# Fixed TensorE order for the value projection of a prefix, and other edits, in a hybrid decoder layer on eight cores

## The chip, the cores and the metric

One Trainium2 chip; the program runs on 8 of its NeuronCores, one copy on each. The metric is the device time in microseconds (us) of the slowest core. PE is TensorE, PEld its weight loads, ACT ScalarE, DVE VectorE, POOL GpSimd, SP SyncE. SPq, ACTq and POOLq are the queues that these engines issue transfers from.

## What is computed

One decoder layer on a prompt of 4 x 2048 tokens (16 learned tokens in front of each) and on 128 single-token samples, model width 2048, hidden width 5632. The input projection has 6144 columns: q, f, i and an output gate for 8 heads of a gated linear recurrence, and value and gate for a convolution module.

```python
z = _rmsnorm(h, g_mix) @ w_in                    # q, f, i, og | ga, gb
fgate = lb + (1.0 - lb) * jax.nn.sigmoid(f)      # k = 1 - fgate, v = i
# S_t = diag(f_t) S_{t-1} + k_t v_t^T ;  o_t = S_t^T silu(q_t)
u = ga * jax.nn.sigmoid(gb)                      # then a causal depthwise conv, width 31
h = h + concat(o_a, o_b) @ w_out
hf = _rmsnorm(h, g_ffn)
h = h + (jax.nn.silu(hf @ w_gate) * (hf @ w_up)) @ w_down
```

The outputs are the normed rows, the recurrent states and the last 30 conv inputs, for prompt and samples.

## The kernel before, in words

Each core takes half of a prompt sequence (1024 rows, the "main" tiles) and 16 samples. It needs the recurrent state at the start of its half, so it first runs over the 1040 rows before it, in reversed order (the "prefix"; zeros for the first half). Matmuls are in bf16; weights are read as f32 by DMAs that POOL issues and that cast.

**Stages.** (1) *Value stage*: `prep` (L474) loads a 128-row tile of x, ScalarE takes the sum of squares (L445) and the root (L340, L342), VectorE scales it to bf16 (L453; ScalarE at L449 for the main tiles), TensorE transposes it in two halves (L465) and VectorE copies them out of PSUM with the norm's gain (L469). Nine prefix tiles, the last of 16 rows with the 16 samples behind it. The value columns of w_in come in four slabs of 256 columns (`stream_wb`, L498), one in each of four buffers; for each slab and tile 16 matmuls (L524) and an eviction by ScalarE (L528, L532). (2) *F stage*: four slabs of f columns into the same four buffers, 24 products (L556), with a scan on VectorE (L566), transposes (L578) and the state product (L593) of each head. The nine main tiles are prepared meanwhile. (3) Four passes of two heads: projections (`feat`, L636, and L719) woven with the recurrence (`recurrence`) and the samples' update (`samples`) of the pass before. (4) *Conv stage*: eight channel groups. `conv_front` makes u (L958, L963, six products a group), `conv_shift` copies it four times into US, each time shifted by one column, so that a grouped matmul takes four taps at once; `conv_back` does the convolution (L1006), 32 matmuls of 32 columns of weights for each half, and the group norm (L1017 to L1031). u and US have two buffers each: the copies of group g+2 wait for `conv_back(g)`, and u of group g+4 for those copies. (5) Output projection (L1183), (6) gate and up projections (L636), (7) down projection (L1328, for the samples L1350, four column tiles of 32).

**What sets the order.** `Prog.op` records each operation with a cost in us and its dependencies. `schedule` (L104) then places all operations by list scheduling: on each engine, of those that can start first (within a tolerance), the one recorded first. A transfer costs its issuing engine `cost`, and is modelled to end by the rates at L152 to L157, one server for POOL and one for the others. The order on each engine's queue is that of this plan, and the chip keeps to it.

**Places that the change touches.** The gate list (L507) makes the load of x tiles 4 and 5 wait for slab 0 and of tiles 6 to 8 for slab 1. The two transfers of tile 8 (L479, L483) write one tile, and the second waits for the first. x tiles have five buffers, the bf16 tiles two. `samples` (L859) loads a block of states (L856), updates it and stores it (L897), 16 blocks in all. `conv_shift` (L972) issues 16 transfers of 32 rows of 2104 bytes. The constants beyond the identity are loaded behind tile 6 (L512).

Of the kernel before, what the change touches and what calls it, by code (L numbers as in the profile page):

```python
# [32 lines left out]
class Prog:  # L33
# [70 lines left out]
    def schedule(self):  # L104
# [18 lines left out]
        while left:  # L123
# [24 lines left out]
            if o.key is not None:  # L148
                free[e] = s + c
                qn, other = ("pool", "sp") if e == "pool" else ("sp", "pool")  # L150
                t0 = max(server[qn], s + c)
                dur = o.nb / (250e3 if qn == "pool" else 325e3)  # L152
                both = max(0.0, server[other] - t0)
                if qn == "pool":
                    dur = dur / 0.16 if dur / 0.16 <= both else dur + both * 0.84
                server[qn] = t0 + dur
                o.end = t0 + dur + 2.2  # L157
            else:
                if e == "act" and o.aset:
                    if aset and aset != o.aset:  # L160
                        c += 1.3
                    aset = o.aset
                free[e] = s + c
                o.end = s + c
# [89 lines left out]
def cpe(n, cnt=1):  # L254
    return cnt * max(0.031, n / 2400.0 + 0.003)
# [35 lines left out]
def build_nc():  # L291
# [31 lines left out]
    with ExitStack() as es:  # L323
# [21 lines left out]
        def dma(eng, out, in_, rd=(), wr=(), key=None, nb=0, prio=None, after=()):  # L345
            def fn(e, sem):
                e.dma_start(out=out, in_=in_).then_inc(sem, 16)  # L347
            return op(eng, fn, rd, wr, cost=(1.1 if eng == "pool" else 0.08), key=key, nb=nb, ndma=1, prio=prio,
                      after=after)
# [3 lines left out]
        def nxt(name, lst):  # L353
            i = rot.get(name, 0)
            rot[name] = i + 1
            return lst[i % len(lst)]
# [48 lines left out]
        def w3(t, n):  # L405
# [29 lines left out]
           [cvec.s("t")], [cvec.s("t")], cost=.3, aset=1)  # L435
        op("dve", lambda e: e.tensor_scalar(out=c1, in0=ct, scalar1=-0.25, scalar2=0.25, op0=ALU.mult, op1=ALU.add),
# [19 lines left out]

        def transpose16(xb, xbr, n, dst3, dreg, t0, gcol, tb):
            for hf in range(2):
# [9 lines left out]
                op("pe", tr, [xbr, identb.r], px=[b], cost=.75)  # L468
# [38 lines left out]
        gate = [None, None, None, None, 0, 0, 1, 1, 1]  # L507
        for ti, (t0, n) in enumerate(ptiles):
            prep(ti, t0, n, xTp3, xTp.s(ti), t0, False, 2094 if ti == 8 else None,
                 () if gate[ti] is None else [wbop[gate[ti]]])  # L510
            if ti == 6:
                dma("sp", cst.f[:, 128:NCST], cst_d[:, 128:NCST], wr=[cst.s("rest")], key="cst", nb=425e3)  # L512
        op("dve", lambda e: e.tensor_copy(out=indb.b, in_=cst.f[:, C_IND:C_IND + 64]), [cst.s("rest")], [indb.r],
           cost=.2)
        for si in range(4):
            wt, wv = vslab[si]
            for ti, (t0, n) in enumerate(ptiles):
                b = nxt("bulk", BULK)
                src, st0, sn, sreg = (xTp3, t0, n, xTp.s(ti)) if ti < 8 else (xT83, 0, 32, xT8.r)

                def vm(e, b=b, st0=st0, sn=sn, wv=wv, src=src):
                    ins = None
                    for k in range(16):
                        ins = e.matmul(ps(b)[0:sn, 0:256], src[:, k, st0:st0 + sn], wv[:, k, :], start=(k == 0),  # L524
                                       stop=(k == 15))
                    return ins
                op("pe", vm, [wt.r, sreg], px=[b], cost=cpe(256, 16))
                op("act", lambda e, b=b, ti=ti, n=n, si=si: e.activation(  # L528
                    out=Vp3[0:n, ti, si * 256:(si + 1) * 256], in_=ps(b)[0:n, 0:256], func=AF.Copy),
                   [], [Vp.s((ti, si))], px=[b], cost=cact(256))  # L530
                if ti == 8:
                    op("act", lambda e, b=b, si=si: e.activation(  # L532
                        out=VS.b[0:32, si * 256:(si + 1) * 256], in_=ps(b)[0:32, 0:256], func=AF.Copy),
                       [], [VS.s(si)], px=[b], cost=cact(256))
# [324 lines left out]
        def samples(gp):  # L859
            q, fks = qb_[gp % 2], fks_[gp % 2]  # L860
            q3 = q.b.rearrange("p (h t) -> p h t", t=1040)
            for gi in range(4):
# [34 lines left out]
                dma("sp", shn_d[s0:s0 + 8, h].rearrange("s k v -> k s v"), S03, rd=[S0.r],  # L897
# [74 lines left out]
        def conv_shift(g):  # L972
            u = ub_[g % 2]
            US = US_[g % 2]
            US3 = US.b.rearrange("p (s t) -> p s t", t=1052)

            def shifts(e, sem):
                for r in range(4):
                    for q in range(4):
                        e.dma_start(out=US3[32 * r:32 * r + 32, q, :],  # L980
                                    in_=u.b[32 * q:32 * q + 32, r:r + 1052]).then_inc(sem, 16)
            op("sp", shifts, [u.r], [US.r], cost=3.0, key="us%d" % (g % 2), nb=.6e6, ndma=16)
# [57 lines left out]
        def sample_hist():  # L1040
            dma("sp", wrp.f[0:120, :], wrep_d, wr=[wrp.r], key="wrep", nb=490e3)
# [398 lines left out]
def _consts():  # L1440
# [15 lines left out]
    cst[:, C_M32:C_M32 + 32] = 0.5 * np.tile(eye[0:32, 0:32], (4, 1))  # L1456
# [86 lines left out]
```

## Time and profile before

| | |
|---|---|
| runs of the kernel | 1743.2, 1743.85, 1744.38 us, median 1743.85 |
| the profiled execution | 1743.26 us |
| its span (slowest core, core 5) | 1741.7 us; all cores 1732.0 to 1741.7 |
| mean granted TensorE clock | 0.989 of full speed |
| PE busy | 1653.7 us (95%), 13252 matmuls |
| PEld / DVE / ACT / POOL busy | 1165.6 / 517.7 / 519.7 / 152.3 us |
| chain that ended last | PE 87%, DMA 5%, ACT 3%, DVE 2% |
| w_in, x, w_gate loads: landing after issue (median) | 13.7, 9.9, 9.9 us |
| shift copies (128 of 65.8 KB) / state loads (512 KB) | 5.3 / 5.0 us |

A row of the page's groups names line, engine, operation, output and input. "Idle before" is the time that the engine stood still ahead of these instructions, with the releaser that ended it. Only idle time of TensorE counts here directly; that of another engine counts where TensorE waits for it in turn.

### The profile page before, as it was taken

The page shows a single profiled execution, that of the slowest core. Times are in us where ns is not written, and L with a number is a line of the kernel's source. Part 1 is how long each engine was busy: PE and PEld are TensorE (multiplying, and loading weights), DVE is VectorE, ACT ScalarE, POOL GpSimd, SP SyncE. Part 2 cuts the span into 40 slices and gives each one's busy share as a digit, 9 for nine tenths or more (in the row PEclk, how much of TensorE's full clock was granted, in tenths as well). Part 3 has the DMA queues.
Part 4 walks back from the last instruction along what each step waited for, and adds up shares of the span by engine and source line. Part 5 has one row for each costly group of instructions (what it writes and reads, how often), then busy time and mean ns, then how long its engine had stood idle before and what let it go on. Part 6 is the DMA issues. An engine that isn't in the chain of part 4 may idle for free.

```text
span 1741.7 us, 31946 instructions; the slowest of 8 cores (1732.0 to 1741.7 us)
## 1 busy us (share of the span) xinstructions
PE 1653.7 (95%) x13252; PEld 1165.6 (67%) x13252; DVE 517.7 (30%) x949; ACT 519.7 (30%) x979; POOL 152.3 (9%) x112
## 2 busy tenths in 40 slices
PE   2799999999999898999999999999999999999998
PEld 2687677676665453446666666666666688888887
DVE  3408726566563443442111111111111100111116
ACT  2527436677655575111001000100010010110102
POOL 1000111111212000001010100101010000000000
PEclk9899999999999899999999999999999999999999
DMA  9977556668779935439674738465565366656665
GB/s 213 210 94 137 94 73 94 116 107 142 151 149 193 235 91 109 145 121 153 83 93 53 97 49 141 59 87 70 77 80 67 49 106 102 92 91 91 92 122 200
DMA packets 268331, 197.23 MB, mean 113 GB/s; under 512 B 5243, under 2 KB 256507, under 8 KB 263855
## 3 DMA queue, kind: packets, MB, share of 16 engines
q0 software_dynamic: 210304, 111.15, 50.4%
q1 hardware_dynamic: 57597, 83.00, 15.5%
q8 instruction: 106, 1.74, 0.4%
q10 hardware_dynamic: 288, 1.05, 0.1%
q14 instruction: 36, 0.29, 0.1%
HBM read 271.57 MB, written 28.04 MB: 172 GB/s over the span
## 4 chain that ended last, share of the span: by engine, by line
PE 87%; DMA 5%; ACT 3%; DVE 2%; issue 2%; SPq 1%; POOL 0%; ACTq 0%; DVEq 0%; POOLq 0%
PE PS L636 51%; PE PS L1328 18%; PE PS L1183 6%; PE PS L524 3%; DMA arena<-w_in 2%; PE PS L719 2%; PE PS L556 2%; DMA arena<-xall 2%; PE PS L1006 1%; SPq L980 1%; DMA arena<-arena 1%; PE PS L465 1%; PE PS L1350 1%; PE PS L880 0%; ACT arena L445 0%
## 5 line engine op out<-in xcount | busy, mean ns | idle before, releaser
L636 PE MATMUL PS<-arena 128*128 128x344 bf16 (+4 forms) x6144 | 923.1, 311 | 12.2 <-DVE arena L963 11.4
L636 PEld LDWEIGHTS PS<-arena 128*128 128x128 bf16 x6144 | 596.7, 98 | 318.3 <-issue 15.1
L1328 PE MATMUL PS<-arena 128*128 128x256 bf16 x2816 | 310.4, 273 | 0.0
L1328 PEld LDWEIGHTS PS<-arena 128*128 128x128 bf16 x2816 | 274.9, 98 | 34.4 <-issue 1.7
L1284 DVE TENSOR_TENSOR arena<-PS,arena 128x352 bf16<-128x352 f32 (+1 forms) x132 | 68.6, 519 | 544.5 <-PE PS L636 544.0
L1282 ACT ACTIVATE arena<-PS 128x352 f32<-128x352 f32 (+1 forms) x132 | 60.7, 460 | 554.3 <-PE PS L636 554.3
L1183 PE MATMUL PS<-arena 128*128 128x512 bf16 x512 | 113.1, 379 | 2.0 <-ACT arena L1031 1.7
L1337 ACT ACTIVATE arena<-arena 128x256 bf16<-128x256 f32 x64 | 26.7, 417 | 275.8 <-DVE arena L1335 275.8
L1335 DVE TENSOR_TENSOR arena<-PS,arena 128x256 f32<-128x256 f32 x64 | 27.2, 424 | 253.7 <-PE PS L1328 245.5
L1183 PEld LDWEIGHTS PS<-arena 128*128 128x128 bf16 x512 | 49.6, 98 | 60.8 <-issue 3.4
L347 POOL DMA_DIRECT2D arena<-w_gate x22 | 25.1, 1142 | 696.0 <-PE PS L636 492.8
L524 PE MATMUL PS<-arena 128*128 128x256 bf16 (+1 forms) x576 | 68.8, 282 | 14.1 <-DMA arena<-w_in 13.3
L445 ACT ACTIVATE arena<-arena 128x2048 bf16<-128x2048 f32 (+2 forms) x26 | 49.7, 1910 | 105.3 <-DVE arena L1190 78.8
L524 PEld LDWEIGHTS PS<-arena 128*128 128x128 bf16 (+1 forms) x576 | 57.2, 101 | 24.4 <-issue 16.2
L469 DVE TENSOR_TENSOR arena<-PS,arena 128x1024 bf16<-128x1024 bf16 (+2 forms) x52 | 59.9, 1160 | 19.1 <-PE PS L465 16.2
L347 POOL DMA_DIRECT2D arena<-w_in x32 | 38.3, 1196 | 292.7 <-PE PS L524 113.5
L556 PE MATMUL PS<-arena 128*128 128x344 bf16 (+1 forms) x384 | 60.6, 316 | 0.0
L719 PE MATMUL PS<-arena 128*128 128x256 bf16 x512 | 59.4, 273 | 0.7 <-ACT arena L706 0.6
L465 PE MATMUL PS<-arena 128*128 128x128 bf16 (+2 forms) x416 | 29.8, 225 | 31.7 <-DVE arena L453 16.1
L719 PEld LDWEIGHTS PS<-arena 128*128 128x128 bf16 x512 | 48.8, 98 | 7.6 <-issue 0.9
L556 PEld LDWEIGHTS PS<-arena 128*128 128x128 bf16 x384 | 37.3, 100 | 19.1 <-issue 0.2
L465 PEld LDWEIGHTS PS<-arena 128*128 128x128 bf16 (+2 forms) x416 | 25.7, 101 | 36.2 <-issue 33.7
(161 smaller groups left out, 1096.1 us busy)
## 6 DMA issues: line engine op xcount, KB each, us to landing
arena<-w_in POOLq DMA_DIRECT2D x32, 1024.0 KB, 13.7
arena<-xall SPq DMA_DIRECT2D x24, 1024.0 KB, 9.9
arena<-w_gate POOLq DMA_DIRECT2D x22, 1024.0 KB, 9.9
arena<-w_up POOLq DMA_DIRECT2D x22, 1024.0 KB, 12.8
arena<-w_down POOLq DMA_DIRECT2D x8, 2816.0 KB, 22.6
arena<-arena SPq DMA_DIRECT2D x128, 65.8 KB, 5.3
arena<-sh SPq DMA_DIRECT2D x16, 512.0 KB, 5.0
shn<-arena SPq DMA_DIRECT2D x16, 512.0 KB, 6.2
```

Source lines behind the costliest of these rows:

```text
L347: e.dma_start(out=out, in_=in_).then_inc(sem, 16)
L445: op("act", lambda e: e.activation(out=xb[0:n, :], in_=xt[0:n, :], func=AF.Square, scale=D ** -0.5, accum_out=ssb.f[0:n, col:col + 1]), xr ...
L465: ins = e.transpose(out=p3[:, k, 0:n], in_=xb[0:n, (hf * 8 + k) * 128:(hf * 8 + k + 1) * 128], identity=identb.b[0:n, 0:n])
L469: op("dve", lambda e, p3=p3, hf=hf: e.tensor_tensor(out=dst3[:, hf * 8:hf * 8 + 8, t0:t0 + n], in0=p3[:, :, 0:n], in1=vcol(gcol + hf * 8, ...
L524: ins = e.matmul(ps(b)[0:sn, 0:256], src[:, k, st0:st0 + sn], wv[:, k, :], start=(k == 0), stop=(k == 15))
L556: ins = e.matmul(ps(b)[:, 0:n], wv[:, k, m * 128:(m + 1) * 128], xTp3[:, k, c0:c0 + n], start=(k == 0), stop=(k == 15))
L636: ins = e.matmul(ps(b)[:, 0:n], wv[:, k, m * 128:(m + 1) * 128], src3[:, k, c0:c0 + n], start=(k == 0), stop=(k == 15))
L719: ins = e.matmul(ps(b)[0:n, 0:256], xT3[:, k, c0:c0 + n], wiv[:, k, :], start=(k == 0), stop=(k == 15))
L1183: ins = e.matmul(ps(b), mix3[:, k, ti * 128:ti * 128 + 128], w3(wo[cb], 512)[:, k, :], start=(first and k == ks[0]), stop=(last and k == k ...
L1282: op("act", lambda e: e.activation(out=sg.f[:, 0:n], in_=ps(bg)[:, 0:n], func=AF.Silu), [], [sg.r], px=[bg], cost=cact(n), aset=1)
L1284: op("dve", lambda e: e.tensor_tensor(out=hm3[:, fc, c0:c0 + n], in0=ps(bu)[:, 0:n], in1=sg.f[:, 0:n], op=ALU.mult), [sg.r], [hmid.s((fc, ...
L1328: ins = e.matmul(ps(b)[:, 0:256], hm3[:, k, ti * 128:ti * 128 + 128], wv[:, k, :], start=(k == 0), stop=(k == NFF - 1))
```

## The change

- The planner's prices: 300 KB/us for each queue, a share of 0.2 for POOL's and 0.8 for the other's transfers while both are at work, 4.0 us behind a POOL transfer, 0.4 us for an issue that is not POOL's.
- Two small ScalarE operations at the start, of which the second loads the table of Ln.
- x tiles: tile 4 waits for slab 0, tiles 5 and 6 for slab 1, tiles 7 and 8 for slab 2; tile 8 comes ahead of 7. The constants come behind all of them; the cast of the indicator goes into `sample_hist`.
- The value stage's TensorE work gets a fixed order (`seq`), by dependencies from each operation to the next. The short tile's four products become one of 64 matmuls, four column tiles of 32 in one bank (`vlast`).
- The state blocks are stored from ACT's queue.
- `conv_shift`: four transfers a group instead of 16, each with 128 rows of 2104 bytes written, and read from 32 partitions, four rows of each that start one element apart. The columns of the diagonals are laid out to match.

```diff
@@ -149,12 +149,12 @@
                 t0 = max(server[qn], s + c)
-                dur = o.nb / (250e3 if qn == "pool" else 325e3)
+                dur = o.nb / 300e3
                 both = max(0.0, server[other] - t0)
-                if qn == "pool":
-                    dur = dur / 0.16 if dur / 0.16 <= both else dur + both * 0.84
+                sh = 0.2 if qn == "pool" else 0.8
+                dur = dur / sh if dur / sh <= both else dur + both * (1.0 - sh)
                 server[qn] = t0 + dur
-                o.end = t0 + dur + 2.2
+                o.end = t0 + dur + (4.0 if qn == "pool" else 2.2)
             else:
@@ -345,7 +345,7 @@
                 e.dma_start(out=out, in_=in_).then_inc(sem, 16)
-            return op(eng, fn, rd, wr, cost=(1.1 if eng == "pool" else 0.08), key=key, nb=nb, ndma=1, prio=prio,
+            return op(eng, fn, rd, wr, cost=(1.1 if eng == "pool" else 0.4), key=key, nb=nb, ndma=1, prio=prio,
                       after=after)
@@ -433,6 +433,9 @@
            [cvec.s("t")], [cvec.s("t")], cost=.3, aset=1)
+        op("act", lambda e: e.activation(out=rs16.f[:, 0:8], in_=ct, func=AF.Square), [cvec.s("t")], [rs16.r], cost=.2)
+        op("act", lambda e: e.activation(out=rs16.f[:, 0:8], in_=rs16.f[:, 0:8], func=AF.Ln, bias=EPS),
+           [rs16.r], [rs16.r], cost=.2, aset=2)
         op("dve", lambda e: e.tensor_scalar(out=c1, in0=ct, scalar1=-0.25, scalar2=0.25, op0=ALU.mult, op1=ALU.add),
@@ -454,6 +457,8 @@
+        trops = []
+
         def transpose16(xb, xbr, n, dst3, dreg, t0, gcol, tb):
@@ -465,7 +470,7 @@
                     return ins
-                op("pe", tr, [xbr, identb.r], px=[b], cost=.75)
+                trops.append(op("pe", tr, [xbr, identb.r], px=[b], cost=.75))
                 op("dve", lambda e, p3=p3, hf=hf: e.tensor_tensor(
@@ -504,34 +509,61 @@
         vslab = [stream_wb(2048 + i * 256) for i in range(4)]
-        gate = [None, None, None, None, 0, 0, 1, 1, 1]
-        for ti, (t0, n) in enumerate(ptiles):
+        gate = [None, None, None, None, 0, 1, 1, 2, 2]
+        for ti in (0, 1, 2, 3, 4, 5, 6, 8, 7):
+            t0, n = ptiles[ti]
             prep(ti, t0, n, xTp3, xTp.s(ti), t0, False, 2094 if ti == 8 else None,
                  () if gate[ti] is None else [wbop[gate[ti]]])
-            if ti == 6:
-                dma("sp", cst.f[:, 128:NCST], cst_d[:, 128:NCST], wr=[cst.s("rest")], key="cst", nb=425e3)
-        op("dve", lambda e: e.tensor_copy(out=indb.b, in_=cst.f[:, C_IND:C_IND + 64]), [cst.s("rest")], [indb.r],
-           cost=.2)
-        for si in range(4):
+        dma("sp", cst.f[:, 128:NCST], cst_d[:, 128:NCST], wr=[cst.s("rest")], key="cst", nb=425e3)
+
+        def vmat(ti, si):
             wt, wv = vslab[si]
-            for ti, (t0, n) in enumerate(ptiles):
-                b = nxt("bulk", BULK)
-                src, st0, sn, sreg = (xTp3, t0, n, xTp.s(ti)) if ti < 8 else (xT83, 0, 32, xT8.r)
-
-                def vm(e, b=b, st0=st0, sn=sn, wv=wv, src=src):
-                    ins = None
-                    for k in range(16):
-                        ins = e.matmul(ps(b)[0:sn, 0:256], src[:, k, st0:st0 + sn], wv[:, k, :], start=(k == 0),
-                                       stop=(k == 15))
-                    return ins
-                op("pe", vm, [wt.r, sreg], px=[b], cost=cpe(256, 16))
-                op("act", lambda e, b=b, ti=ti, n=n, si=si: e.activation(
-                    out=Vp3[0:n, ti, si * 256:(si + 1) * 256], in_=ps(b)[0:n, 0:256], func=AF.Copy),
-                   [], [Vp.s((ti, si))], px=[b], cost=cact(256))
-                if ti == 8:
-                    op("act", lambda e, b=b, si=si: e.activation(
-                        out=VS.b[0:32, si * 256:(si + 1) * 256], in_=ps(b)[0:32, 0:256], func=AF.Copy),
-                       [], [VS.s(si)], px=[b], cost=cact(256))
+            t0, n = ptiles[ti]
+            b = nxt("bulk", BULK)
+
+            def vm(e):
+                ins = None
+                for k in range(16):
+                    ins = e.matmul(ps(b)[0:n, 0:256], xTp3[:, k, t0:t0 + n], wv[:, k, :], start=(k == 0),
+                                   stop=(k == 15))
+                return ins
+            o_ = op("pe", vm, [wt.r, xTp.s(ti)], px=[b], cost=cpe(256, 16))
+            op("act", lambda e: e.activation(out=Vp3[0:n, ti, si * 256:(si + 1) * 256], in_=ps(b)[0:n, 0:256],
+                                             func=AF.Copy), [], [Vp.s((ti, si))], px=[b], cost=cact(256))
+            return o_
+
+        def vlast():
+            b = nxt("bulk", BULK)
+
+            def vm(e):
+                ins = None
+                for k in range(16):
+                    for q in range(4):
+                        ins = e.matmul(ps(b)[32 * q:32 * q + 32, 0:256], xT83[:, k, :], vslab[q][1][:, k, :],
+                                       start=(k == 0), stop=(k == 15))
+                return ins
+            o_ = op("pe", vm, [xT8.r] + [vslab[q][0].r for q in range(4)], px=[b], cost=2.0)
+            for q in range(4):
+                sl = slice(q * 256, q * 256 + 256)
+                op("act", lambda e, q=q, sl=sl: e.activation(out=Vp3[0:16, 8, sl], in_=ps(b)[32 * q:32 * q + 16, 0:256],
+                                                             func=AF.Copy), [], [Vp.s((8, q))], px=[b], cost=cact(256))
+                op("act", lambda e, q=q, sl=sl: e.activation(out=VS.b[0:32, sl], in_=ps(b)[32 * q:32 * q + 32, 0:256],
+                                                             func=AF.Copy), [], [VS.s(q)], px=[b], cost=cact(256))
+            return o_
+
+        T_, seq = {}, []
+        for i, ti in enumerate((0, 1, 2, 3, 4, 5, 6, 8, 7)):
+            T_[ti] = trops[2 * i:2 * i + 2]
+        for ti in range(4):
+            seq += T_[ti]
+        seq += [vmat(ti, si) for si in range(2) for ti in range(4)]
+        seq += T_[4]
+        seq += [vmat(4, 0), vmat(4, 1)] + [vmat(ti, 2) for ti in range(3)] + T_[5] + [vmat(3, 2), vmat(4, 2)] + T_[6]
+        seq += [vmat(ti, si) for ti in (5, 6) for si in range(3)]
+        seq += T_[8] + [vlast()] + [vmat(ti, 3) for ti in range(3)] + T_[7] + [vmat(ti, 3) for ti in range(3, 7)]
+        seq += [vmat(7, si) for si in range(4)]
+        for p, o_ in zip(seq, seq[1:]):
+            o_.deps.setdefault(p, False)
@@ -894,7 +926,7 @@
                    cost=cact(1024))
-                dma("sp", shn_d[s0:s0 + 8, h].rearrange("s k v -> k s v"), S03, rd=[S0.r],
+                dma("act", shn_d[s0:s0 + 8, h].rearrange("s k v -> k s v"), S03, rd=[S0.r],
                     key="Sn%d" % ((gp * 4 + gi) % 3), nb=524e3)
@@ -975,11 +1007,11 @@
             def shifts(e, sem):
-                for r in range(4):
-                    for q in range(4):
-                        e.dma_start(out=US3[32 * r:32 * r + 32, q, :],
-                                    in_=u.b[32 * q:32 * q + 32, r:r + 1052]).then_inc(sem, 16)
-            op("sp", shifts, [u.r], [US.r], cost=3.0, key="us%d" % (g % 2), nb=.6e6, ndma=16)
+                for q in range(4):
+                    v = u.b[32 * q:32 * q + 32, 0:1052]
+                    src = bass.AP(v.tensor, v.offset, [v.ap[0], (1, 4), (1, 1052)])
+                    e.dma_start(out=US3[:, q, :], in_=src).then_inc(sem, 16)
+            op("sp", shifts, [u.r], [US.r], cost=2.0, key="us%d" % (g % 2), nb=1.1e6, ndma=4)
@@ -1038,6 +1070,8 @@
         def sample_hist():
+            op("dve", lambda e: e.tensor_copy(out=indb.b, in_=cst.f[:, C_IND:C_IND + 64]), [cst.s("rest")], [indb.r],
+               cost=.2, after=[P.ops[-1]])
             dma("sp", wrp.f[0:120, :], wrep_d, wr=[wrp.r], key="wrep", nb=490e3)
@@ -1453,7 +1487,7 @@
     cst[:, C_IDC:C_IDC + 128] = eye - np.float32(1.0 / 128)
-    cst[:, C_M32:C_M32 + 32] = 0.5 * np.tile(eye[0:32, 0:32], (4, 1))
+    cst[:, C_M32:C_M32 + 32] = 0.5 * np.repeat(eye[0:32, 0:32], 4, axis=0)
     return cst
@@ -1487,7 +1521,7 @@
     cwp = np.concatenate([cw, np.zeros((1, 1024), f32)], axis=0)
-    vecT[:, V_WT:V_WT + 256] = cwp.reshape(8, 4, 8, 4, 32).transpose(1, 4, 2, 3, 0).reshape(128, 256)
+    vecT[:, V_WT:V_WT + 256] = cwp.reshape(8, 4, 8, 4, 32).transpose(4, 1, 2, 3, 0).reshape(128, 256)
     vecT[:, V_W30:V_W30 + 8] = chunks(cw[30])
```

## Rows read from the trace of the kernel before

**Rows 1.** Busy time by stretches; columns: us, then each engine's, granted clock, DMA share, GB/s

```profile
31.20:75.30 44.10, 30.15 (x280) 24.53 (x281) 24.88 (x23) 21.69 (x39) 0.00 (x0) 0.88 1.04 233
199.90:552.00 352.10, 341.82 (x2911) 238.42 (x2911) 200.92 (x465) 212.84 (x386) 71.44 (x44) 1.00 0.75 124
562.90:574.40 11.50, 0.07 (x5) 0.08 (x2) 0.72 (x2) 2.17 (x5) 0.76 (x1) 0.68 1.23 247
651.90:659.50 7.60, 0.00 (x0) 0.03 (x1) 3.35 (x5) 3.71 (x6) 0.83 (x1) 0.76 1.00 145
789.40:1741.70 952.30, 944.23 (x7428) 700.30 (x7425) 129.02 (x245) 104.98 (x288) 62.26 (x48) 1.00 0.61 93
```

**Rows 2.** TensorE's waits: line, releaser, us in total, times, longest

```profile
PE PS L524 <- DMA arena<-w_in: 13.3, 1, 13.3
PE PS L636 <- DVE arena L963: 11.4, 1, 11.4
PE PS L1006 <- DMA arena<-arena: 7.7, 1, 7.7
```

**Rows 3.** The issue of slabs 0 to 3 (timeline), and each one's landing after its issue

```profile
1.57 4.71 POOL L347 DMA_DIRECT2D arena<-w_in  x4 [0.87 <-POOLq L292]
...
DMA to landing us min/median/max: 29.5/29.5/29.5
...
DMA to landing us min/median/max: 41.5/41.5/41.5
...
DMA to landing us min/median/max: 56.7/56.7/56.7
...
DMA to landing us min/median/max: 70.2/70.2/70.2
```

**Rows 4.** Timeline of TensorE: start, us, line, count: value matmuls, a transposed tile, column tiles

```profile
74.43 48.07 PE L524 MATMUL PS<-arena 128*128 128x256 bf16 x432
...
136.83 1.06 PE L465 MATMUL PS<-arena 128*128 128x128 bf16 x16
...
1449.60 1.39 PE L1350 MATMUL PS<-arena 128*32 128x256 bf16 x44
```

**Rows 5.** Landing of single 1 MB x tiles: issued at 31.2, and at 600.6 beside w_out

```profile
DMA to landing us min/median/max: 13.3/13.3/13.3
...
DMA to landing us min/median/max: 8.6/8.6/8.6
```

**Rows 6.** Landing of the w_in slabs issued at 78.8 and at 107.1

```profile
DMA to landing us min/median/max: 17.1/17.1/17.1
...
DMA to landing us min/median/max: 13.7/13.7/13.7
```

**Rows 7.** Timeline of TensorE in the conv stage, behind a wait and later

```profile
574.35 4.04 PE L636 MATMUL PS<-arena 128*128 128x356 bf16 x16 [11.43 <-DVE arena L963]
...
580.60 2.58 PE L636 MATMUL PS<-arena 128*128 128x356 bf16 x16
...
659.50 3.46 PE L1006 MATMUL PS<-arena 128*32 128x512 bf16 x32 [7.70 <-DMA arena<-arena]
...
663.43 1.91 PE L1006 MATMUL PS<-arena 128*32 128x512 bf16 x32
```

**Rows 8.** Chain of waits: first issue and last landing of two groups' copies; all 128 landings

```profile
555.50 0.52 SPq L980
...
566.24 7.33 DMA arena<-arena
...
643.00 0.51 SPq L980
...
652.75 6.62 DMA arena<-arena
...
DMA to landing us min/median/max: 2.0/5.3/8.0
```

**Rows 9.** The issues of the state stores, durations in ns

```profile
L347 SPq DMA_DIRECT2D shn<-arena x16: 372/380/997, 278.6 to 546.3; - x16
```

## The prediction, made before the changed kernel was run

> **What bounds the kernel now.** I read the stretches first [rows 1]. In the last 952 us TensorE is busy for 944.2: nothing of the change is in there and nothing can be won. From 199.9 to 552 it is busy 341.8 of 352.1 us. The holes are elsewhere: 14.0 us between 31.2 and 75.3, 13.3 us before that in front of the first value matmul, and two blocks in the conv stage with almost no matmul, 11.5 and 7.6 us long. TensorE's waits [rows 2] name the owners: slab 0 (13.3), the write of u at L963 (11.4), and the shift copies (7.7). So the kernel is bound by TensorE, except where two streams feed it late: weights and tiles at the start, shift copies in the middle.
>
> **The value stage.** The four slabs are issued from 1.57 on and land 29.5, 41.5, 56.7 and 70.2 us after their issues, at about 31.1, 44.3, 60.7 and 75.3 [rows 3]. Until 74.4 the planner's order lets TensorE do 144 of the 576 value matmuls. The other 432 stand in one block of 48.07 us, 0.111 us each, which ends at 122.4 [rows 4]. The change puts work under the landings. Tiles 0 to 3 are transposed before slab 0 is there, eight products of slabs 0 and 1 follow, then two of tile 4. Behind slab 2 remain 22 of the 32 long products, 22 x 16 x 0.111 = 39.2 us. The short tile in four column tiles costs what L1350 shows: 44 matmuls of 256 columns in 1.39 us, so 64 take 2.0, against 64 x 0.111 = 7.1 now. The transposes of tiles 5 to 8 take 3 x 1.06 and some 0.7, 3.9 [rows 4]. Sum 45.1.
>
> When slab 2 lands is not in the trace. Not earlier than about 54: tile 7 (1.05 MB) and the rest of the constants (0.43 MB) no longer run ahead of it, at 233 GB/s [rows 1] 6.4 us less than 60.7. Not later than 60.7, as nothing is added ahead of it. I take 58, since tile 7 was only partly moved by then. The stage ends at 103 (99 to 106). Slab 3 is needed some 21 us after slab 2, at about 79, and comes by 75 to 80. Tile 7 is gated by slab 2 as well; with the 13.3 us that a tile needed beside a slab [rows 5] and some 6 us for norm, transpose and copy it is ready at 77, and TensorE wants it at 87. Both are covered. If that cover fails, each microsecond of lateness beyond it costs one.
>
> **What is late next.** The last four products are those of tile 7 with slabs 0 to 3, so each weight buffer stays in use to the end. Now the first F slab is issued at 78.75, when slab 0 is through, and is there long before 122.4. After the change its buffer comes free three products before the end, at 103 - 5.3 = 97.7. Later slabs took 17.1 us beside tile loads and 13.7 without [rows 6]. At that moment the tile buffers are full and wait for transposes, so I take 13.7: F begins at 111.7, not at 103. TensorE waits 8.7 us there. Two transposes of main tiles, ready by then, can go into the gap (2.1 us taken out of the F stage). After 11.4 us of idling now, the first 16 matmuls at L636 take 4.04 us where a later 16 take 2.58 [rows 7], and the granted clock over that block is 0.68 [rows 1]: part of it at 1.2 GHz instead of 2.4. I charge the same 1.5 us here. Sum: 122.4 - 111.7 + 2.1 - 1.5 = **11.3 us gained**. The gap may be 4.6 (the slab in 9.9, w_gate's median on the page) to 12.1 us (17.1).
>
> **The shift copies.** Four copies a group instead of 16, with the same bytes. An issue takes SP 0.52 to 0.64 us; from 555.50 to 566.24 it issues the 16 copies of group 2, the last lands 7.33 us later, and only then may L963 write u [rows 8]: 18.1 us. Four issues take 2.5 us. But the copies are four times as large, and w_out loads run beside them, so landing is not shown. Floor: 2.5 + 5.3, the landing of the small ones, 7.8 us. Ceiling: 18.1 as now. Between them stands a 1.05 MB tile load beside the same w_out loads, 8.6 us [rows 5]. I take 9.5 from release to landing: 8.6 saved of the 11.4, and the 1.5 us of slow clock. For the last group the copies run alone, where a small one lands in 2.0 us; its 16 issues fill 643.0 to 652.75 and the last copy, which meets the w_gate load, takes 6.62 [rows 8]. With four it is all there by about 643.0 + 2.5 + 3.5 = 649 (3.5 lies between that 2.0 and the 5.0 of a 512 KB state load on the page), before TensorE asks at 651.8: the 7.7 go, and 3.46 - 1.91 = 1.5 us of slow clock [rows 7]. Behind it ScalarE's chain of L1025 and L1031 must move up as well; it is busy 3.7 of this block's 7.6 us [rows 1], so it has room, and I charge 1.5 us for what it does not follow. Together 8.6 + 1.5 + 7.7 + 1.5 - 1.5 = **17.8 us gained**. In a full round six front products of 2.58 us and two grouped ones of 1.91 [rows 7], 19.3 us, hide the copies now, and go on doing so.
>
 No row here shows such a copy of this size; by the rule it would take about twice as long as the 128-partition tile load. The third rival below prices this from rows.
>
> **Edits costed at nothing.** The 16 sample stores move from SP to ScalarE: 16 x 0.38 us = 6.1 us of issuing [rows 9]. They wait for what the copy L895 ahead of them waited for already. Behind them on ScalarE are the evictions of the projections; between 199.9 and 552 ScalarE is busy 212.8 of 352.1 us, which is the cover; without it 6.1 us. Freed SP may start state loads and shifts earlier, which nobody on the path waits for; bound 3 us the other way. The two early ScalarE operations load a table 1.3 us ahead of tile 0, and slab 0, at 31.1, hides it. The constants' load and the cast of the indicator move behind the tiles and are first used long after. The new column order of the diagonals is data alone. The planner's prices order everything else anew: in 199.9 to 552 only 10.3 us are idle, so it can hardly win more than 3 us; it could lose up to 15 if it places a recurrence step ahead of its inputs. I take 0.
>
> **Sum.** The profiled execution took 1743.26 us, 1741.7 of it span, and the median of the runs is 1743.85, 0.6 more. 1743.3 - 11.3 - 17.8 = 1714.2, rounded to **1714.5**. Own range, from the bounds: 1706 to 1722.
>
> **The rivals.**
> 1. *The forecast*: 0.58.
> 2. *The start is given back.* F's first slab takes 17.1 us, mains do not fit into the gap, slab 2 lands at 60.7: 3.4 + 2.1 + 2.7 less, 1722.5. For it: one later slab did take 17.1. Against: the tile buffers are full then. Chance 0.12, together with a planner's order that loses some 8 us in 199.9 to 552.
> 3. *Slow copies.* Read from 32 partitions, the group needs twice 8.6 us beside w_out, 17.2, and at the end 10.0, two state loads of 512 KB at the page's 5.0 one after the other. The first wait then keeps 10.5 of 11.4 us, the last 1.2 of 7.7. Gain 0.9 + 6.5 instead of 17.8: 1724.6. Against: today's copies read and write 32 partitions, in 2.0 us each when alone. Chance 0.14.
> 4. *More than the forecast*, slab 2 at 54, F slab in 9.9, copies in 7.8: 1714.2 - 4 - 3.8 - 1.7 = 1705. Chance 0.08.
> 5. *Slower.* The copies of a group run one behind the other at the 8.0 us of the slowest small one, 32 us. A full round covers 19.3 us of it, so each of six groups would stall for 12.7, 76 in all, against 22 now with the slow clock: 1743.3 - 11.3 + 54 = 1786. It decides from the point at which a group takes 19.3 + (22 + 11.3) / 6 = 24.9 us. For it speaks only that no copy of this form is in the trace. Chance 0.04.
> 6. *No effect*: the order written down comes out as the planner's and copies stay issue-bound; 1740 to 1747. A fixed chain of dependencies cannot be reordered, so 0.04.
>
> **How the numbers follow.** This kernel's measurement can tell about 0.2%, 3.5 us, from no change. Cases 1 to 4 are faster, 0.92; case 6 is split, 0.03 the same, 0.01 slower; with case 5 slower is 0.05. The range 1704 to 1728 holds cases 1, 2, most of 3 and of 4, and leaves out 5 and 6 and some tails, under 0.2.
>
> **What would show it.** Right: no TensorE wait before the first value matmul but for slab 0; last value matmul at about 103; then a wait on w_in of some 9 us before the first F product, with a lower clock after it; L963's wait below 4 us; no wait of the grouped conv matmuls on the last shift; 32 copies of 263 KB issued at about 0.6 us. Wrong: a landing of these copies above 12 us, slab 2 later than 61, well over 10 us idle between the F and the conv stage, or anything lost behind the last conv group.

## The result and the profile after

The changed kernel takes 1735.07 us (median of 5 runs, 1734.98 to 1739.04) beside 1743.85 (5 runs, 1743.2 to 1745.59): ratio 0.9956, 95% interval 0.9941 to 0.997. Run again beside the last set of experiments it gave 1733.54 beside 1744.18, ratio 0.9942 (0.9926 to 0.9958). It is faster by 8 to 11 us, where 29 were forecast, and lies outside the range. Here and below, executions in which the cores of one die or both ran slowed, at a lower granted clock, are left out of times and ratios.

The stretches of the changed kernel, core 0, cut at its own stage ends (us, then each engine's busy time, granted clock, DMA share, GB/s):

```profile
31.20:75.30 44.10, 28.04 (x199) 21.88 (x198) 6.30 (x5) 10.89 (x23) 0.00 (x0) 0.77 0.97 209
75.30:117.80 42.50, 41.21 (x461) 37.01 (x460) 10.89 (x11) 23.41 (x46) 3.42 (x3) 1.00 0.24 78
117.80:127.90 10.10, 3.14 (x41) 2.44 (x38) 6.03 (x5) 8.87 (x11) 1.15 (x1) 0.74 1.16 129
...
784.60:1736.20 951.60, 944.10 (x7427) 700.15 (x7425) 129.04 (x245) 104.89 (x288) 62.26 (x48) 1.00 0.61 93
```

The first row answers to the first of [rows 1]: the stretch that was to be filled has more idle time than before, 16.1 us against 14.0, and a lower clock. The last row is as before. TensorE's waits (line, releaser, us in total, times, longest):

```profile
PE PS L527 <- ACT arena L531: 13.5, 2, 7.1
...
PE PS L588 <- DMA arena<-w_in: 3.1, 1, 3.1
PE PS L527 <- ACT arena L340: 2.5, 1, 2.5
PE PS L1038 <- DMA arena<-arena: 2.0, 1, 2.0
PE PS L527 <- DMA arena<-w_in: 1.0, 1, 1.0
```

Of [rows 2], the wait for slab 0 is down to 1.0 us, the 11.4 at the write of u are gone, and the copies cost 2.0, in the middle of the conv stage and no longer at its last group. New at the top is a wait of the value matmuls (L527) on ScalarE's eviction L531, which no step of the prediction had. The timelines of TensorE, ScalarE and VectorE show it (start, us, idle before and releaser):

```profile
30.70 8.67 PE L527 MATMUL PS<-arena 128*128 128x256 bf16 x64 [1.01 <-DMA arena<-w_in]
45.80 3.57 PE L527 MATMUL PS<-arena 128*128 128x256 bf16 x16 [6.43 <-ACT arena L531]
56.47 7.67 PE L527 MATMUL PS<-arena 128*128 128x256 bf16 x48 [7.10 <-ACT arena L531]
...
67.57 10.56 PE L527 MATMUL PS<-arena 128*128 128x256 bf16 x80 [2.54 <-ACT arena L340]
...
127.93 16.66 PE L588 MATMUL PS<-arena 128*128 128x352 bf16 x96 [3.11 <-DMA arena<-w_in]
```

```profile
42.68 1.91 ACT L448 ACTIVATE arena<-arena 128x2048 bf16<-128x2048 f32 x1 [18.07 <-DMA arena<-xall]
...
45.17 0.36 ACT L531 ACTIVATE arena<-PS 128x256 bf16<-128x256 f32 x1
53.16 1.91 ACT L448 ACTIVATE arena<-arena 128x2048 bf16<-128x2048 f32 x1 [7.62 <-DMA arena<-xall]
...
55.96 1.19 ACT L531 ACTIVATE arena<-PS 128x256 bf16<-128x256 f32 x4
```

```profile
66.09 1.22 DVE L474 TENSOR_TENSOR arena<-PS,arena 128x1024 bf16<-128x1024 bf16 x1 [0.17 <-DVE arena L474]
```

Four products (64 matmuls) fill the four PSUM banks by 39.4. ScalarE's next instruction is not their eviction but tile 4's sum of squares (L448), for whose x tile it has waited 18.1 us. One eviction follows, then ScalarE waits 7.6 us for tile 5 with the next ones behind. TensorE stands still each time.

The stage's third wait, 2.5 us and put down to ScalarE's L340, is another one. The product behind it reads tile 4, whose second copy out of PSUM by VectorE (the last line above) ends at 67.31, 0.26 us before the product starts; the same 2.5 us stand on all eight cores in the change, E1, E7, E9 and E10.

The pattern was in the trace before the change (core 5), where no more than two evictions stood behind such a wait and TensorE lost 0.6 us to them, once:

```profile
44.54 1.91 ACT L445 ACTIVATE arena<-arena 128x2048 bf16<-128x2048 f32 x1 [6.10 <-DMA arena<-xall]
...
47.03 0.64 ACT L528 ACTIVATE arena<-PS 128x256 bf16<-128x256 f32 x2
```

Where the time went, stage by stage, as medians over the eight cores, each stage cut at its first or last matmul in the core's timeline ("gap": end of the value stage to the first F product; "middle": end of F to the first grouped conv matmul; "conv": from there to the last grouped one):

| kernel | value stage ends | gap | F begins | F | middle | conv | output projection begins |
|---|---|---|---|---|---|---|---|
| before | 122.3 | 0 | 122.2 | 75.4 | 325.5 | 135.8 | 659.3 |
| after | 118.2 | 9.7 | 128.6 | 74.4 | 327.3 | 124.1 | 656.1 |
| after, second time (E9) | 117.2 | 8.7 | 125.2 | 74.4 | 327.8 | 123.8 | 653.0 |

So the start of F, forecast 10.5 us earlier (111.7), came 3 to 6 us later, and conv gained 12. The slowest cores themselves: core 5 before, core 0 after; F begins 5.5 us later, conv is 15.4 us shorter (138.9 to 123.5), and core 0's middle stage is 7.6 us longer than core 5's was (334.6 against 327.0).

### The profile page after: what moved, and what is told of

Its sections match the earlier page's. It is cut to its first block, busy times and chain, and to the rows that moved or that the text cites. A ratio compares the mean times of both kernels' runs of the same rounds, so it can differ in the third digit from the quotient of the medians.

```text
span 1736.2 us, 31827 instructions; the slowest of 8 cores (1724.9 to 1736.2 us)
## 1 busy us (share of the span) xinstructions
PE 1655.8 (95%) x13252; PEld 1165.2 (67%) x13252; DVE 523.1 (30%) x949; ACT 518.4 (30%) x979; POOL 151.2 (9%) x112
## 3 DMA queue, kind: packets, MB, share of 16 engines
q1 hardware_dynamic: 39421, 74.60, 13.7%
## 4 chain that ended last, share of the span: by engine, by line
PE 87%; DMA 4%; DVE 3%; ACT 3%; issue 2%; DVEq 0%; POOL 0%; ACTq 0%; SPq 0%; POOLq 0%
PE PS L668 50%; PE PS L1362 18%; PE PS L1217 6%; DMA arena<-w_in 3%; PE PS L588 3%; PE PS L527 3%; PE PS L751 2%; PE PS L1038 1%; PE PS L470 1%; DMA arena<-xall 1%; PE PS L1384 1%; DMA scn<-arena 0%; PE PS L912 0%; DVE arena L691 0%; DVE arena L921 0%
## 5 line engine op out<-in xcount | busy, mean ns | idle before, releaser
L668 PEld LDWEIGHTS PS<-arena 128*128 128x128 bf16 x6144 | 596.9, 98 | 306.9 <-issue 4.0
L1362 PE MATMUL PS<-arena 128*128 128x256 bf16 x2816 | 310.4, 273 | 0.0
L1362 PEld LDWEIGHTS PS<-arena 128*128 128x128 bf16 x2816 | 274.8, 98 | 34.5 <-issue 1.7
L1217 PEld LDWEIGHTS PS<-arena 128*128 128x128 bf16 x512 | 49.6, 98 | 60.8 <-issue 3.4
L448 ACT ACTIVATE arena<-arena 128x2048 bf16<-128x2048 f32 (+2 forms) x26 | 49.6, 1909 | 115.6 <-DVE arena L1224 78.8
L527 PE MATMUL PS<-arena 128*128 128x256 bf16 x512 | 64.3, 292 | 17.1 <-ACT arena L531 13.5
L474 DVE TENSOR_TENSOR arena<-PS,arena 128x1024 bf16<-128x1024 bf16 (+2 forms) x52 | 60.1, 1161 | 53.5 <-PE PS L470 50.3
L527 PEld LDWEIGHTS PS<-arena 128*128 128x128 bf16 x512 | 53.1, 105 | 27.4 <-issue 18.4
L347 POOL DMA_DIRECT2D arena<-w_in x32 | 38.1, 1190 | 335.8 <-PE PS L527 108.0
L751 PE MATMUL PS<-arena 128*128 128x256 bf16 x512 | 59.2, 273 | 0.1
L470 PE MATMUL PS<-arena 128*128 128x128 bf16 (+2 forms) x416 | 31.1, 231 | 26.8 <-DVE arena L456 20.8
L751 PEld LDWEIGHTS PS<-arena 128*128 128x128 bf16 x512 | 49.1, 98 | 6.9 <-issue 0.2
L588 PEld LDWEIGHTS PS<-arena 128*128 128x128 bf16 x384 | 37.3, 100 | 22.8 <-issue 3.4
## 6 DMA issues: line engine op xcount, KB each, us to landing
arena<-w_in POOLq DMA_DIRECT2D x32, 1024.0 KB, 12.6
```

The lines of the kernel that those rows point to most:

```text
L448: op("act", lambda e: e.activation(out=xb[0:n, :], in_=xt[0:n, :], func=AF.Square, scale=D ** -0.5, accum_out=ssb.f[0:n, col:col + 1]), xr ...
L470: ins = e.transpose(out=p3[:, k, 0:n], in_=xb[0:n, (hf * 8 + k) * 128:(hf * 8 + k + 1) * 128], identity=identb.b[0:n, 0:n])
L474: op("dve", lambda e, p3=p3, hf=hf: e.tensor_tensor(out=dst3[:, hf * 8:hf * 8 + 8, t0:t0 + n], in0=p3[:, :, 0:n], in1=vcol(gcol + hf * 8, ...
L527: ins = e.matmul(ps(b)[0:n, 0:256], xTp3[:, k, t0:t0 + n], wv[:, k, :], start=(k == 0), stop=(k == 15))
L588: ins = e.matmul(ps(b)[:, 0:n], wv[:, k, m * 128:(m + 1) * 128], xTp3[:, k, c0:c0 + n], start=(k == 0), stop=(k == 15))
L668: ins = e.matmul(ps(b)[:, 0:n], wv[:, k, m * 128:(m + 1) * 128], src3[:, k, c0:c0 + n], start=(k == 0), stop=(k == 15))
```

## The experiments

Theory 1: the value stage is held by the order on ScalarE. Theory 2: the F stage starts late because tile 7's four products, the last of the value stage, hold all four weight buffers. Theory 3: what conv gained is the copies. Ratios are to the kernel before, run in the same set, with 95% intervals.

**E1, evictions first.** Three dependencies, nothing else; in the traces the order on every engine but ScalarE is that of the changed kernel.

```diff
+        for ti, k in ((4, (3, 0)), (5, (4, 1)), (6, (1, 2))):
+            sqops[ti].deps.setdefault(evops[k], False)
```

`sqops` and `evops` hold the operations of L448 and L531.

> The changed kernel with three order constraints on ScalarE alone: the sum of squares of x tiles 4, 5 and 6 comes behind the evictions of the products (3,0), (4,1) and (1,2). Theory 1 (evictions stand in ScalarE's queue behind a sum of squares that waits for its x tile, so the four PSUM banks stay full): TensorE's waits at L527 on ScalarE, 6.4, 7.1 and 2.5 us, go; the value stage then ends 45 us after slab 2 (58), at 103 to 107 instead of 118, the F stage begins 11 us earlier, and the time is 1722 to 1727. Rival: the x tiles and slab 2 hold TensorE just as long, the waits only change their names; the stage ends after 113 and the time is within 3 us of 1735.

Measured: 1719.24 us, ratio 0.9858 (0.9818 to 0.9897). The value stage ends at 103.0 (median core), F begins at 112.8. TensorE's timeline on its slowest core:

```profile
28.94 9.10 PE L527 MATMUL PS<-arena 128*128 128x256 bf16 x64
40.00 7.15 PE L527 MATMUL PS<-arena 128*128 128x256 bf16 x64 [1.96 <-DMA arena<-w_in]
...
50.58 3.65 PE L527 MATMUL PS<-arena 128*128 128x256 bf16 x32 [2.54 <-DVE arena L474]
57.80 8.24 PE L527 MATMUL PS<-arena 128*128 128x256 bf16 x48 [3.56 <-DMA arena<-w_in]
```

and ScalarE's longest waits of the stage, first in the changed kernel:

```profile
ACT arena L448 <- DMA arena<-xall: 32.5, 6, 18.1
```

then in E1:

```profile
ACT arena L448 <- DMA arena<-xall: 9.2, 5, 3.2
```

The waits on L531 are gone. What is left are waits for slabs 1 and 2, which the prediction knew, and the 2.5 us for tile 4's copies, now put down to VectorE's L474, which the expectation had wrongly counted among those that go. The value stage ends at the near edge of what was expected; F begins 15.8 us earlier, where 11 were expected, and the time is 3 us below the expected range. Theory 1 holds and was worth more than expected: three order constraints gain some 15 us beyond the change, more than the change itself.

**E2, slab 0 free earlier.** The tail of the fixed order with tile 7's first three products ahead.

```diff
-        ... T_[7] + [vmat(ti, 3) for ti in range(3, 7)]
-        seq += [vmat(7, si) for si in range(4)]
+        ... T_[7] + [vmat(7, si) for si in range(3)]
+        seq += [vmat(ti, 3) for ti in range(3, 8)]
```

> The changed kernel with another tail of the fixed order: tile 7's products with slabs 0, 1, 2 come ahead of slab 3's products with tiles 3 to 7, so slab 0's buffer is free 7 us earlier. Theory 2 (the F stage begins late because the last four products hold all four weight buffers): the load of the first F slab goes out 7 us earlier, F begins 120 to 123 instead of 128.6 (median over cores), and the time falls by 5 to 7 us, to 1728 to 1730. Rival: F is paced by the preparation of the main tiles and its end stays where it is (203); time within 2 us of 1735.

Measured: 1732.79 us, ratio 0.9943 (0.9924 to 0.9962), not to be told from the change itself; the time is behind the expected 1730, and F's start behind the expected 123. The gap fell from 9.7 to 2.7 us, but the value stage ended at 121.8, so F began at 125.1. Of the 3.6 us that the stage lost, 2.7 are in the order: from the first product with slab 2 to the end it takes 47.8 us (median) instead of 45.1, as the product behind tile 7's own transpose waits 2.5 us for the PSUM copies, which four other products had covered.

**E3, 16 copies in the changed kernel; E4, four copies in the kernel before.** Only the form of the copies (and the columns' layout) differs; the traces show the same order on the other engines.

```diff
-                for q in range(4):
-                    v = u.b[32 * q:32 * q + 32, 0:1052]
-                    src = bass.AP(v.tensor, v.offset, [v.ap[0], (1, 4), (1, 1052)])
-                    e.dma_start(out=US3[:, q, :], in_=src).then_inc(sem, 16)
+                for r in range(4):
+                    for q in range(4):
+                        e.dma_start(out=US3[32 * r:32 * r + 32, q, :], ...)
```

> The changed kernel with the 16 shift copies a group of before (planner prices untouched, so that the order on every engine is the same). Theory 3 (the four copies are what the conv stage gained): first grouped conv matmul to last takes 134 to 138 us instead of 124 (median over cores), the waits at L963's counterpart and on the last group's copies return, and the time is 1744 to 1749. Rival: the new order of the stage gave it; the stage keeps 124 to 126 and the time is within 2 us of 1735.

Measured: 1751.51 us, ratio 1.0047 (1.003 to 1.0064), a little beyond the expected time. Conv takes 137.8 us instead of 124.1, and the wait for the copies is back on its slowest core:

```profile
PE PS L1038 <- DMA arena<-arena: 19.8, 2, 11.6
```

> The kernel before with the four copies a group alone (planner prices untouched, same order on every engine). Theory 3: the wait at L963 (9 to 11.6 us over the cores) falls to 1 to 4 us, that on the last group's copies (2.6 to 9.2) to 0 to 1; the stage shortens by 10 to 13 us in the median core and by up to 17 in the slowest, time 1728 to 1734. Rival: the larger copies land late beside the w_out loads and the wait at L963 keeps over 8 us; time over 1738.

Measured: 1731.78 us, ratio 0.9936 (0.9914 to 0.9958). Conv takes 126.4 instead of 135.8, a little less gain than the expected 10 to 13; on the slowest core the wait at L963 is 3.6 us. Theory 3 holds both ways. The copies alone are worth what the whole change is, and the rest of the change, as it stands, makes the kernel slower by 0.3 to 0.6% (in E3 F begins at 127.2, 5 us later than before).

**E5 and E6, E1 together with two other tails.** E5 has E2's tail. E6:

```diff
+        seq += T_[8] + T_[7] + [vmat(7, si) for si in range(3)] + [vlast()] + [vmat(ti, 3) for ti in range(8)]
```

> E1's order on ScalarE and E2's tail of the fixed order together. Theory 2 by now: of the 9.7 us between the value stage's end and the F stage's start in E1 some 7 go, as slab 0's buffer is free 7 us earlier; but E2 also ended its value stage 3.7 us later, so that only 3.5 came through. Expected: F begins at 107 to 110 (median core) against 112.8 in E1, time 1713 to 1717. Rival: the F stage is paced by the main tiles; its end stays at 187 and the time at 1719.

Measured: 1726.54 us, ratio 0.9872 (0.9835 to 0.9909); the kernel before took 1748.79 in this set, so the ratio is to be compared and not the time. Value stage 106.8, gap 5.8, F begins at 112.5, as in E1. The ratio is the rival's, but not for its reason: F did not begin earlier, because the stage in front of it ended 3.8 us later, so whether the main tiles pace F is not tested.

> As E5, but tile 7 is transposed right behind tile 8 and its products with slabs 0 to 2 stand ahead of the short tile's product and of all of slab 3's, so slab 0's buffer is free some 19 us before the stage's end. Theory 2: no wait on w_in in front of F, F begins within 1 us of the value stage's end, 103 to 106, time 1709 to 1714. Rival: tile 7, loaded behind slab 2, is not ready so early and TensorE waits for it instead; value stage ends 107 or later, time 1716 or more.

Measured: 1722.78 and 1724.45 us, two executions and so no interval. Value stage 108.0, gap 1.1 us, F begins at 109.1, but the output projection at 639.0, as in E1 (638.3). The numbers are the rival's; its reason, a late tile 7, accounts for 0.5 us, and the product behind the tile's transpose waited 2.4 more for its own PSUM copies.

**E7 and E10, the old prices; E8, stores from SP; E9, the changed kernel again.**

> The changed kernel with the planner's prices of before (rates, shares, latency, 0.08 us an issue). Theory 4: the stretch from the end of F to the first grouped conv matmul, 328.5 us after against 326.6 before (median core), is what the new prices cost, at most 3 us; with the old ones it is 326 to 327 and the time 1733 to 1736, same within 2 us. Rival: the new prices carry part of the conv stage's gain; then conv is over 127 us and the time 1738 or more.

Measured: 1733.58 us, ratio 0.9925 (0.9893 to 0.9957). The middle stage takes 327.2 us and conv 123.6, about as expected.

> The changed kernel with the state stores back on SP's queue. Theory: nothing on the path waits for them, time within 2 us of 1735. Rival A: on ScalarE they cost up to their 6.1 us of issuing, then this one is 1729 to 1732. Rival B: on SP they hold back state loads and copies, then it is 1738 to 1742.

Measured: 1737.09 us, ratio 0.9936 (0.9917 to 0.9956), the same as the change within the intervals. The planner also orders other work anew here, from 281 us on, and conv takes 126.2 us instead of 124, so this says that the two arrangements are worth the same, to within the intervals, and not what a store costs on either queue.

> The changed kernel itself once more, beside the three others, since w_gate and w_up loads landed later in the second set of runs (14 and 17 us in the median instead of 9.5 and 12.3) and absolute times of different sets should not be compared. Theory: ratio to the kernel before within 0.994 to 0.997, as at first. Rival: on this chip the changed order is worth more or less; then the ratios of all other runs have to be read against this one.

Measured: ratio 0.9942, as at first.

> The changed kernel with the planner's old prices. E7's ratio was 0.9925 against 0.9956 of the change as it stands, and its value stage ended at 114.8 instead of 118.2. Theory: the new prices cost the change 3 to 6 us by where they put evictions and sums of squares on ScalarE; ratio 0.002 to 0.0035 below that of the changed kernel in this set. Rival: no difference; the two within 0.0015 of each other.

Measured: 1734.49 us, ratio 0.9945 (0.9926 to 0.9964), beside 0.9942. The difference that E7 seemed to show is not there. In the profiles the value stage does end earlier with the old prices, at 113.5 instead of 117.2, and the output projection begins at 647.6 instead of 653.0; but the profiled execution (1731.09 us) is the fastest of E10's six, and the medians of the times do not show it. Neither prices nor stores explain the middle stage: it is 327.2 to 327.6 in E7, E8 and E10 as in the change, 325.5 before.

The old prices do not repair the value stage; they move its wait to VectorE. TensorE and VectorE on core 1 of E10:

```profile
52.85 10.97 PE L527 MATMUL PS<-arena 128*128 128x256 bf16 x80 [15.14 <-DVE arena L474]
...
48.89 1.29 DVE L456 TENSOR_SCALAR arena<-arena 128x2048 bf16<-128x2048 f32 x1 [19.45 <-ACT arena L342]
50.09 1.22 DVE L474 TENSOR_TENSOR arena<-PS,arena 128x1024 bf16<-128x1024 bf16 x1
```

Here tile 3's copies out of PSUM (L474) stand behind the scaling of tile 4 (L456), which waits for the same load through ScalarE. On all cores of E7 and E10 TensorE waits 9.8 to 15.1 us there, and less than 2 us for evictions.

**E11 and E12, the covered tail, with the new and with the old prices.**

```diff
+        seq += T_[8] + T_[7] + [vlast()]
+        seq += [vmat(7, si) for si in range(3)] + [vmat(ti, 3) for ti in range(8)]
```

> E1's order on ScalarE, and the tail: tile 8 transposed, tile 7 transposed, the short tile's product (it covers the PSUM copies of tile 7), tile 7 with slabs 0 to 2, then slab 3 with all tiles. Against E6 the product of tile 7 behind its own transpose is covered (2.4 us there), against E1 slab 0's buffer is free 12.5 us earlier. Theory 2: value stage ends at 101 to 104, F begins within 1.5 us, some 8 us earlier than in E1; ratio to before 0.981 to 0.984 (1710 to 1715 beside 1743). Rival: as in E5 and E6 the head start is lost again before the output projection; ratio 0.985 to 0.988 as E1.

Measured: 1719.68 us, ratio 0.9872 (0.9848 to 0.9896), outside the expected ratios and inside the rival's. Value stage 103.0, gap 4.0, F begins at 107.1, 5.7 us earlier than in E1. But F takes 77.4 instead of 73.8 and the middle 328.8 instead of 327.4, and the output projection begins at 640.4: in the median core nothing is left. On core 1 (TensorE's timeline, the issue of the first F slab, and its landing):

```profile
108.18 16.80 PE L588 MATMUL PS<-arena 128*128 128x352 bf16 x96 [5.30 <-DMA arena<-w_in]
...
85.97 1.15 POOL L347 DMA_DIRECT2D arena<-w_in  x1 [79.68 <-PE PS L527]
...
DMA to landing us min/median/max: 22.1/22.1/22.1
```

The slab goes out 12 us earlier than in E1 and then takes 22.1 us instead of 14.5. The tile loads beside it are not enough to explain that: cores 0, 5 and 7 have the same two, issued and landing at nearly the same times, and their slab lands in 12.7 to 14.7 us. On those three F begins without a gap, and cores 0 and 5 reach the output projection at 632.8 and 630.8, where E1 has 638.9 and 640.6. Core 7 loses the gain in its middle stage (333.8 us), and the slowest core sets the time. So the early issue can pay where the slab lands in time; why the landings differ stays open. And the gap had not been idle: in E1 and in the change 40 transposing matmuls of main tiles stand in it, 3.3 us of TensorE's work, which now lies in F. Theory 2 is right about what ends the gap and wrong about what that is worth.

> E11 with the planner's old prices. Theory: with ScalarE's order held by constraints the prices matter for the value stage no longer, so within 0.0015 of E11. Rival: the old prices gain 3 us also here, somewhere behind the value stage.

Measured: 1716.07 us, ratio 0.9841 (0.9823 to 0.986), the fastest of all and 28 us under the kernel before. Value stage 101.3, F begins at 105.3, output projection at 631.8. The ratio is 0.0031 below E11's, as the rival had it, where at most 0.0015 was expected; but its interval overlaps those of E11 and E1, so how much of it is the prices stays open.

## Why the prediction was wrong, step by step

**The value stage: the step that failed.** The prediction let the stage end 45.1 us behind slab 2's landing at 58, at 103. It costed TensorE's work and the loads; the evictions on ScalarE had no term in it. Slab 2 landed at 4.0 + 54.0 = 58.0 us, as forecast, and slab 3 at 66.9, earlier than the forecast 75 to 80, which TensorE did not need; the short tile's 64 matmuls took 1.93 us (forecast 2.0); and from the first product with slab 2 to the stage's end it takes 45.1 us on each of the eight cores, the forecast sum. But that product starts at 73.1 us (median) and not at 58: the stage ends at 118.2, and the 15 us lie in front of it. With ScalarE's order repaired it starts at 57.2, and the stage ends at 103.0. What was missed is the queue of the engine that empties PSUM. The evictions cost 13.5 us of waits on core 0 (11.6 to 17.3 on the others), and what the slow clock adds behind them: 16 matmuls take 3.57 and 48 take 7.67 us, where later 48 take 5.41 (those that start at 97.54). The granted clock is 0.77 over these 44 us. The repair (E1) gives back 15.8 of the 20.6 us by which the forecast missed.

The prediction asked what must land before TensorE can go on, and not what is queued behind the instruction that waits for an x tile, a question that it did put to the state stores. Only tile 5's load is gated later than before; tile 4's gate is the old one, but the fixed order puts a fourth product in front of its arrival, and that fills the last bank. The planner's own arithmetic shows why ScalarE's order came out so: `schedule`, worked through for the changed kernel, lands tile 4 at 26.8 us and tile 5 at 31.1, so that ScalarE takes them up before the first and before the second eviction; on core 0 they landed at 42.5 and 53.1, and the order stayed.

**The gap before F: right.** Forecast 8.7 us, measured 9.7 and 8.7; the slab landed after 14.7 us on core 0 (9.5 to 17.8 over the cores) instead of 13.7; transposes fill part of it as forecast. The slow clock behind it was mis-sized: the first 96 matmuls take 16.66 us, against 14.28 in the block that begins at 122.43 before, 2.4 us and not 1.5.

**The copies: right mechanism, size off.** Forecast 17.8 us of gain, measured 11.7 in the median core, 13.7 by E3, 9.4 by E4. Two terms were mis-sized. The first is the time from a group's first issue to its last landing, 9.5 us in the sum: beside w_out it is 11.3 to 13.0 (median core, third to sixth group), single copies landing 6.1 to 12.1 us after their issues. TensorE no longer waits at the write of u, where VectorE itself waits 1.6 us; in its place the grouped matmuls wait once for copies, 2.0 us on core 0 and 1.2 to 3.4 over the cores. The second is the wait for the last group, 7.7 us read off the slowest core; it is 2.6 to 3.3 us on four of the eight cores before. The page shows one core, and a gain read from its worst wait is not the gain of the core that is slowest afterwards. The last group's copies land 9.5 us after the first issue (644.4 to 653.9 on core 0), where 6.0 were forecast, and still nothing waits for them on any core.

By the Trainium skill (SBUF — State Buffer, "Door 1: The DMA port swizzle") partitions 0 to 63 reach one half of the 16 ports and 64 to 127 the other, so a copy from 32 partitions reaches 8, but two of a group's four copies read through each half. The prediction's "twice as long" is the rule for one such copy and not for the group. A group without w_out beside it took 7.4 us (the seventh, median core); no run varied the partitions, so what the ports have to do with it is not shown.

**Edits costed at nothing.** The time shows no cost of the stores (E8) and none of the prices (E10), each to within the intervals. The middle stage, forecast at zero with at most 15 lost, lost 1.8 us in the median core and more on the one that was slowest; its cause stays open.

Of the rivals none named this mechanism; "the start is given back" came nearest in place, named loads and not the evictions, and was 12.6 us short in size.

## What to carry to other kernels

When the order of one engine is fixed by hand, fix with it the order of the engine that empties its PSUM banks: an instruction there that waits for a load must stand behind the evictions that are ready before the load lands. Where two engines empty PSUM, as here ScalarE the products and VectorE the transposes, both orders matter (E10). Price a hole only after listing what other work already stands in it, since closing it moves that work. And read a stage's wait on all cores before it enters the sum.

## What the runs showed of the hardware that was not expected

One and the same slab load (1 MB in bf16) took 12.7 to 14.7 us on three cores and 20.2 to 22.7 on the other five of one execution (E11), with the queue in front of it empty and two tile loads beside it on every core. And copies of 65.8 KB that had landed 5.2 to 5.6 us after their issues (core 5 before, fourth group) became copies of 263 KB that landed in 6.1 to 9.7 beside the same w_out loads (core 0 after): four times the bytes for less than twice the time. With a quarter of the issues, first issue to last landing fell from 15.1 to 11.6 us for that group (median core). And one kind of load differs from core to core within one execution: the median landing of w_gate's 1 MB slabs was 9.4 to 15.4 us over the cores in the kernel before, 9.4 to 13.5 in the change, 9.4 to 15.7 when the change ran again, on other cores then. The page shows the slowest core alone, where before and after happened to have 9.9 and 9.5.
